# Delta layer: the input projection of a pair of blocks as seven half products, with weight sums prepared one layer earlier

**Profiler page.** One profiled execution on the slowest core, in us unless ns is written; L12 is line 12 of the kernel. 1 busy time (PEld: TensorE's weight loads), 2 busy tenths in 40 slices (PEclk: granted clock), 3 DMA queues, 4 the chain that ended last, 5 costly groups with the idle time before them and its releaser, 6 DMA issues. The chain is left out here.

```text
span 3984.7 us, 59814 instructions
## 1 busy us (share of the span) xinstructions
PE 3818.9 (96%) x23330; PEld 2661.0 (67%) x23330; DVE 2603.1 (65%) x4954; ACT 1358.6 (34%) x2905; POOL 921.7 (23%) x542
## 2 busy tenths in 40 slices
PE   8999999999999999998999999998999999999987
PEld 5565565555566666665888888887666665666644
DVE  5565666666677767774566666664356777778885
ACT  1222222222111111112333333333345555666563
POOL 0444344344123333231122222222000000000000
PEclk9999999999999999999999999998999999999999
DMA  7333343342544444335000000003201000000000
GB/s 261 140 133 144 127 146 136 117 148 106 189 155 155 133 146 147 128 108 183 25 25 28 23 28 23 20 18 104 75 25 38 32 19 25 33 19 19 19 3 30
DMA packets 199263, 342.12 MB, mean 86 GB/s; under 512 B 22277, under 2 KB 102474, under 8 KB 198858
## 3 DMA queue, kind: packets, MB, share of 16 engines
q1 hardware_dynamic: 198986, 338.26, 24.3%
HBM read 298.90 MB, written 39.33 MB: 85 GB/s over the span
## 5 line engine op out<-in xcount | busy, mean ns | idle before, releaser
L271 PE MATMUL e_ps<-arena 128*128 128x386 f32 (+1 forms) x1960 | 653.9, 487 | 4.4 <-DMA arena<-l_w_in 1.8
L271 PEld LDWEIGHTS e_ps<-arena 128*128 128x128 f32 x1960 | 364.4, 190 | 249.3 <-issue 18.9
L271 PE MATMUL o_ps<-arena 128*128 128x320 f32 x1624 | 461.4, 435 | 14.8 <-PEq L67 3.9
L1757 PE MATMUL d_ps<-hT_in,arena 128*128 128x128 f32 x3072 | 392.1, 282 | 6.6 <-ACT hT_in L1982 4.6
L271 PEld LDWEIGHTS o_ps<-arena 128*128 128x128 f32 x1624 | 300.9, 191 | 143.8 <-issue 14.7
L1757 PEld LDWEIGHTS d_ps<-hT_in,arena 128*128 128x128 f32 x3072 | 359.2, 193 | 22.2 <-ACT hT_in L1982 5.8
L2728 PE MATMUL s_ps<-s_w_out,arena 128*128 128x512 f32 x512 | 242.8, 612 | 0.0
L2523 PE MATMUL s_ps<-hT_in,arena 128*128 128x128 f32 x2016 | 234.2, 275 | 0.0
L2523 PEld LDWEIGHTS s_ps<-hT_in,arena 128*128 128x128 f32 x2016 | 230.4, 192 | 2.4 <-issue 1.4
L663 PE MATMUL e_ps<-e_w_out,e_gt 128*128 128x512 f32 x512 | 224.3, 596 | 0.0
L1204 PE MATMUL o_ps<-o_w_out,o_gt 128*128 128x512 f32 x512 | 222.3, 592 | 0.0
(11 more groups left out here) (545 smaller groups left out, 6887.2 us busy)
## 6 DMA issues: line engine op xcount, KB each, us to landing
arena<-l_w_in SPq DMA_DIRECT2D x48, 1024.0 KB, 7.8
arena<-l_w_in SPq DMA_DIRECT2D x32, 1040.0 KB, 8.3
xb<-x SPq DMA_DIRECT2D x64, 512.0 KB, 4.7
arena<-l_w_in SPq DMA_DIRECT2D x16, 1544.0 KB, 8.9
arena<-l_w_in SPq DMA_DIRECT2D x16, 1280.0 KB, 7.6
arena<-l_w_in SPq DMA_DIRECT2D x32, 504.0 KB, 6.8
arena<-l_w_in SPq DMA_DIRECT2D x16, 768.0 KB, 7.3
o_scratch<-w_ada SPq DMA_DIRECT2D x16, 768.0 KB
```

Of the source, the lines that this page charges most:

```text
L271: m = pe.matmul(bank[(g + k) % 2][:, 0:self.n], rows[:, kk * P:(kk + 1) * P], cols[:, kk, :], start=(kk == 0 and k in (0, 1, 4)), stop=(kk ...
L1757: m = pe.matmul(bank[c % 2][:, t * P:(t + 1) * P], W_in[:, k, (4 * c + t) * P:(4 * c + t + 1) * P], hT[:, k * P:(k + 1) * P], start=(k == ...
```

**Old kernel.**

| what | before |
|---|---|
| timed runs, median (lowest to highest) | 3992.34 us (3987.08 to 3994.43) |
| span of the profiled execution | 3984.7 us |
| PE, DVE, ACT, POOL busy | 3818.9, 2603.1, 1358.6, 921.7 us |
| odd layer, about | 945 to 1865 us |
| delta layer, about | 1865 to 2815 us |
| first to last step of the delta layer (start of the first product of steps 0 and 15) | 1940.8 to 2770.1 us |

**Computes.**

```python
h = rmsnorm(x, g_pre) * (1.0 + scale) + shift
proj = h @ w_in                                  # [2048, 1024] @ [1024, 3792]
qkv_a, z_a, b_a, a_a, ... = split(proj, ...)     # 1536 + 512 + 4 + 4 columns are the delta layer's
qkv = silu(causal_conv(qkv_a, conv_w))
q, k, v = split(qkv, 3);  q, k = l2norm(q), l2norm(k)
# in chunks of 64 rows: (I + L) solved, then the state is carried from chunk to chunk
v_new = u - w @ S;  o = (q * exp(gc)) @ S + attn @ v_new;  S = S * glast + kg.T @ v_new
o_a = rmsnorm(o, g_norm) * silu(z_a)
```

**Modification.** Two blocks are projected together. The rows and columns of the pair are halved (block p and half of the 1024 values on one side, half of the values and half of the columns on the other), which gives a 2x2 by 2x2 product. It is formed by seven half products with sums of the rows and sums of the weights. Column groups: 384 + 384 (twice) and 260 + 260. One unit is one 128-column tile of a half product (four matmuls), or for the 260-wide group half of one (two matmuls); a pair has 7 x (3 + 2 + 3) = 56 units, 28 in each of two steps. Products go alternately into two banks; ACT copies two of them out, DVE adds five.

The sums of weights are made by POOL in the first 12 blocks of the odd layer, in slices of 64 and 29 columns, and stored to memory. In the delta layer the weights no longer lie in SBUF: a ring of six slots is loaded for every half product.

```diff
+class Halved:
+    KINDS = ((0, 0), 3, (1, 0), 0, 1, 2, (1, 1))       # raw quarter, or number of the sum
+    UNITS = (3, 2, 3)
...
+    def load(self, eng, n):
+        group, k = divmod(n, 7)
+        g, slots = group % 3, len(self.ring)
...
+        if n >= slots:
+            eng.wait_ge(*self.made.upto(n - slots))
...
+        eng.dma_start(dst, src).then_inc(self.ring_in[n % slots].sem, 16)
...
+    def unit(self, pe, bank, n, u):
...
+        if u == 0:
+            pe.wait_ge(self.ring_in[n % len(self.ring)].sem, 16 * (n // len(self.ring) + 1))
...
+            if k == 1:
+                pe.wait_ge(*(self.added.upto(group - 1, 5) if g else self.xsum.upto(m, 2)))
+            if k == 2:
+                pe.wait_ge(*self.copied.upto(group, 1))
+            if k == 3:
+                pe.wait_ge(*self.added.upto(group, 1))
+                pe.wait_ge(*self.xdiff.upto(m, 1))
...
+        rows = (self.a11, self.s2, self.a12, self.s3, self.s1, self.a22, self.s4)[k]
...
+            for kk in range(4):
+                made = pe.matmul(to[:, u * P:(u + 1) * P], cols[:, kk * w + u * P:kk * w + (u + 1) * P],
+                                 rows[:, kk * P:(kk + 1) * P], start=opens and u == 0 and kk == 0, stop=(kk == 3),
+                                 skip_group_check=True)
...
+    def combine(self, dve, bank, group, n):
+        dve.wait_ge(*self.made.upto(7 * group + (1, 3, 4, 5, 6)[n]))
...
+        if n == 1:
+            dve.tensor_tensor(c22, c21, frm, ALU.add).then_inc(*self.added.inc())
...
@@ odd layer, SyncE
+            def load_quarters(i):
+                sp.wait_ge(*quarters_stored.before(i))
+                for hk in range(2):
+                    for hc in range(2):
+                        n, ks = 2 * hk + hc, slice(4 * hk, 4 * hk + 4)
+                        sp.dma_start(quarters[:, n, :, 0:QW], ahead.raw[:, ks, bass.ds(i * QW + hc * (QKV // 2), QW)])\
+                          .then_inc(quarters_in.sem, 16)
+                        sp.dma_start(quarters[:, n, :, QW:QW + ZW], ahead.raw[:, ks, bass.ds(i * ZSTEP + QKV + hc * ZH, ZW)])\
+                          .then_inc(quarters_in.sem, 16)
...
                 if not b.last:
                     load_ada(i)
+                if summed:
+                    load_quarters(i)
                 if not b.last_pair:
...
-                    ahead.load_weights(sp)
+                    sp.wait_ge(*quarters_stored.upto(SUM_BLOCKS - 1))
+                    for n in range(RING_EARLY):
+                        ahead.load(sp, n)
...
+                if summed:
+                    store_quarters(i)
...
@@ odd layer, GpSimd
+            def sum_quarters(i):
+                w11, w12, w21, w22 = (quarters[:, n].rearrange("p k c -> p (k c)") for n in range(4))
+                pool.wait_ge(*quarters_in.upto(i))
+                pool.tensor_tensor(w12, w12, w11, ALU.subtract).then_inc(*quarter_part.inc())
...
@@ delta layer, TensorE, ahead of the steps
-            turn_h(0)
-            for n in range(16):
...
-                project(0, n)
...
+            own.turn(pe, 0, 0, hb, bank[0:2], ident, h_ready)
+            own.turn(pe, 0, 1, hb, (bank[4], bank[6]), ident, h_ready)
+            for n, u in own.units(0):
+                own.unit(pe, bank, n, u)
...
+            for at, (n, u) in enumerate(own.units(1)[0:28]):
...
@@ delta layer, TensorE, step i (m is the pair that step i projects half of, none in steps 13 to 15)
-                pieces = list(range(16))
...
+                if m:
+                    units = own.units(m)[0:28] if opening else own.units(m)[28:]
...
                 elif b.last2:
-                    pieces = [None, None, None, (1, 0), (1, 1), (2, 0), (2, 1), (2, 2), (2, 3), (3, 0), (3, 1), (3, 2), (3, 3)]
...
+                    pieces = [(2, 2), None, (2, 3), None, (3, 0), None, (3, 1)] + [None] * 5 + [(3, 2), (3, 3)]
+                else:
+                    pieces = [None] * 12 + [(1, 0), (1, 1), (2, 0), (2, 1)]
...
                 for s in range(5):
...
-                    fill()
+                    if opening and s == 0:
+                        pe.wait_ge(*attn_ready.upto(i))
+                        own.turn(pe, m, 1, hb, (bank[4], bank[6]), ident, h_ready)
+                    fill(1)
                     pe.wait_ge(*X_ready.upto(i, s + 1))
...
-                    fill()
+                    fill(2)
...
@@ delta layer, VectorE, inside the five rounds
+                    if opening:
+                        if s == 0:
+                            own.sum_rows(dve, m)
+                        if s == 1:
+                            own.combine(dve, bank, 3 * m, 0)
...
+                    if s < 3 and not b.last:
+                        convolve(j, s + 1)
```

More of the change, by code:

```diff
@@ L136, in load, with __init__, place, width @@
         eng.dma_start(self.inv[:], inv_d).then_inc(self.loaded.sem, 16)
+class Halved:
+    KINDS = ((0, 0), 3, (1, 0), 0, 1, 2, (1, 1))
+    UNITS = (3, 2, 3)
+    def __init__(self, sem, weights, sums, ring, rows, xb):
+        self.raw, self.sums = weights.rearrange("(k p) n -> p k n", p=P), sums
+        self.ring, self.rows, self.xb = ring, rows, xb
+        self.ring_in = [Signal(sem(f"d_ring{n}")) for n in range(len(ring))]
+        self.x_in = [Signal(sem(f"d_x_in{n}")) for n in range(2)]
+    def place(self, sem, hT, second, sums, cv, zba):
+        self.a11, self.a12, self.a21, self.a22 = hT[:, 0:512], hT[:, 512:D], second[:, 0:512], second[:, 512:D]
+        self.s1, self.s2, self.s3, self.s4 = (sums[:, n, :] for n in range(4))
+        self.cv, self.zba = cv, zba
+        self.turned, self.hT_ready = Signal(sem("turned"), 4), Signal(sem("hT_ready"), 4)
+        self.xsum, self.xdiff = Signal(sem("xsum"), 2), Signal(sem("xdiff"), 2)
+        self.made, self.copied, self.added = Signal(sem("made")), Signal(sem("copied"), 2), Signal(sem("added"), 5)
+    def width(self, g):
+        return ZH if g == 1 else 384
+    def load(self, eng, n):
+        group, k = divmod(n, 7)
+        g, slots = group % 3, len(self.ring)
+        w, kind = self.width(g), self.KINDS[k]
+        if n >= slots:
+            eng.wait_ge(*self.made.upto(n - slots))
+        if isinstance(kind, tuple):
+            hk, hc = kind
+            a = QKV + hc * ZH if g == 1 else hc * (QKV // 2) + 384 * (g // 2)
+            src = self.raw[:, 4 * hk:4 * hk + 4, a:a + w]
+        else:
+            a = 0 if g == 1 else 384 * (g // 2)
+            src = self.sums[g == 1][:, kind, :, a:a + w]
+        dst = self.ring[n % slots][:, 0:4 * w].rearrange("p (k n) -> p k n", k=4)
+        eng.dma_start(dst, src).then_inc(self.ring_in[n % slots].sem, 16)
+    def load_rows(self, eng, i):
+        eng.dma_start(self.xb[:, i % 2, :], self.rows[i * P:(i + 1) * P, :]).then_inc(self.x_in[i % 2].sem, 16)
+    def turn(self, pe, m, p, hb, banks, ident, h_ready):
+        pe.wait_ge(*h_ready.upto(2 * m + p))
+        if m and p == 0:
+            pe.wait_ge(*self.copied.upto(3 * m - 1))
+            pe.wait_ge(*self.added.upto(3 * m - 1))
+        for half in range(2):
+            for k in range(4):
+                t = 4 * half + k
+                n = pe.transpose(banks[half][:, k * P:(k + 1) * P], hb[:, p, t * P:(t + 1) * P], ident[:])
+            n.then_inc(*self.turned.inc())
+    def units(self, m):
+        return [(7 * (3 * m + g) + k, u) for g in range(3) for k in range(7) for u in range(self.UNITS[g])]
+    def unit(self, pe, bank, n, u):
+        group, k = divmod(n, 7)
+        m, g = divmod(group, 3)
+        if u == 0:
+            pe.wait_ge(self.ring_in[n % len(self.ring)].sem, 16 * (n // len(self.ring) + 1))
+            if k == 0:
+                pe.wait_ge(*(self.added.upto(group - 1, 4) if g else self.hT_ready.upto(m, 2)))
+            if k == 1:
[5 more added lines that the diff above has]
+                pe.wait_ge(*self.xdiff.upto(m, 1))
+            if k == 4:
+                pe.wait_ge(*self.copied.upto(group, 2))
+            if k == 5:
+                pe.wait_ge(*self.added.upto(group, 2))
+                pe.wait_ge(*self.hT_ready.upto(m, 4))
+            if k == 6:
+                pe.wait_ge(*self.added.upto(group, 3))
+                pe.wait_ge(*self.xdiff.upto(m, 2))
+        to, w = bank[(group + k) % 2], self.width(g)
+        rows = (self.a11, self.s2, self.a12, self.s3, self.s1, self.a22, self.s4)[k]
+        cols = self.ring[n % len(self.ring)]
+        opens = k in (0, 1, 4)
+        if g == 1:
+            for kk in (2 * u, 2 * u + 1):
+                made = pe.matmul(to[:, 0:w], rows[:, kk * P:(kk + 1) * P], cols[:, kk * w:(kk + 1) * w],
+                                 start=opens and kk == 0, stop=(kk == 3), skip_group_check=True)
+        else:
+            for kk in range(4):
+                made = pe.matmul(to[:, u * P:(u + 1) * P], cols[:, kk * w + u * P:kk * w + (u + 1) * P],
+                                 rows[:, kk * P:(kk + 1) * P], start=opens and u == 0 and kk == 0, stop=(kk == 3),
```

(237 more changed lines are left out.)

327 lines of the change are left out of this document (159 added, 168 removed).

**Estimate beforehand.** PE was taken to set the pace in the delta steps, others keeping up. Terms: -64 + 13 (new waits) + 18 (ends) + 8 (odd layer) = -25 us, giving 3967 us, range 3932 to 4012.

**Outcome.** The kernel now needs 0.59% more time.

The change made the kernel slower: 4015.83 us (4014.8 to 4016.58) against 3993.31 us (3987.08 to 3994.43), ratio 1.0059, 95% interval 1.0045 to 1.0073. The forecast was 3967 us, faster.

What follows compares the result with a forecast made beforehand.

Steps and rivals of the forecast that it cites:

- The saving: Delta layer, PE: an eighth of the projection removed, 4.0 us a block, 64 us over 16 blocks, all on the path.
- VectorE's additions: Projecting steps: 15 additions per pair and two row sums, 4.7 us a step; about 1 us new PE waits each, 13 us.
- The ends: Projection ends three steps before layer's end: 13 us idle PE on step 13; 5 us on the first pair.
- the thin step of before: Thinly filled delta step in the old profile, read as 50 us with PE busy 42 us; basis for step 13's loss.
- The odd layer: Weight-sum slices add about 8,200 small packets to each of 12 blocks; late weights put at 8 us.
- The strongest rival named: Odd layer's packets at 0.069 us each make weights 6 us late in 12 blocks, 4031 us; slower overall given 0.21.

**Why the prediction was wrong.**

**Main cause.** The change is slower because VectorE's convolution, whose operands all lie in SBUF, slows to about a third of its speed beside back-to-back operations of POOL, and the change makes those trains longer: 91 of the layer's multiply-adds took over 0.5 us, against 47 before. Over the delta layer 117 of the 576 multiply-adds overlapped POOL for more than a fifth of their time and took 0.925 us on average; the other 459 took 0.342 us. Before, 130 overlapped, but took 0.564 us: POOL's trains were shorter, and in 14 of the steps one operation of POOL waited for VectorE instead (1.56 to 1.66 us for some 0.75). VectorE works in order, so the joins of the solve's second and third rounds (the subtractions that close a round), which stand behind the convolution, came late, and PE, which opens each round, waited. In the layer's steps 0 to 12 PE's work fell by 39.7 us and its idle time rose by 57.2 us. With the change's two row differences moved from POOL to VectorE and POOL's two products for the output gate held behind the convolution, the same computation took 3975.18 us instead of 4015.83 us.

The Trainium skill, "SBUF — State Buffer", section "Who interferes with whom", states that a DVE instruction with two SBUF inputs contends with a GpSimd instruction that reads SBUF, and one with at most one SBUF input does not (outside its two-port modes). The trace agrees: the join, with one input in PSUM, took 0.41 to 0.42 us with and without POOL beside it. A mask product of VectorE with both inputs in SBUF ran beside the same POOL operation in both kernels. In most steps before, it began 0.1 us ahead of POOL's and took 0.42 us, while POOL's took 1.45 us; in 13 steps after, it began 0.3 to 0.5 us behind and took 1.08 to 1.23 us, while POOL's took 1.28 us. So the one that began later was stretched.

**The saving, said to be 64 us.** An eighth of the projection was to leave PE, 4.0 us a step. It left: with POOL quiet (its gate products behind the convolution, its row differences cut to one column) and VectorE's sums and additions cut as well, PE's busy time in steps 0 to 12 was 668.6 us against 714.7 before, 3.5 us a step. The mechanism was right, the size 0.5 us a step too high. The shortfall lies in the products 260 columns wide: their records fell from 417 to 365, but cost 92.8/365 = 0.254 us each instead of 99.0/417 = 0.237; the 128-wide ones kept theirs (0.128 us). Why is not shown.

**VectorE's additions, said to cost about 1 us of new waits a step.** This is the step that failed: PE's new idle time was 57.2/13 = 4.4 us a step. The additions themselves were sized well: with POOL quiet VectorE's busy time rose by (503.0 - 446.7)/13 = 4.3 us a step, near the 4.7 us forecast, and cutting its additions and sums then shortened the 13 steps from 692.9 to 681.7 us, 0.9 us a step. What was missing is POOL. The forecast weighed VectorE's load by its average share (62% to 76%) and took durations from the kernel before as fixed; it gave the two row differences that the change adds to POOL no cost, and POOL, at 172.5 us in 700 us, was read as having room, not as something that stops VectorE. Of the 4.4 us, 2.8 went when POOL was kept quiet (idle PE 59.6 to 23.8 us in the 13 steps), 0.8 more when VectorE's added work was cut too (to 13.1 us), and 0.8 stayed. The 13 steps took 734.6 us, with POOL quiet 692.9 us: 41.7 us, more than the whole loss.

**The ends, said to lose 13 us on step 13 and 5 us on the first pair.** About right: idle PE grew by 14.1 us on step 13, the first without a projection of the delta layer (0.2 to 14.3 us), and by 5.1 us ahead of step 0 (8.8 to 13.9 us). In time, the approach to step 0 grew by 26.4 us, steps 13 and 14 shrank by 12.9 us together, step 15 and the sparse layer by 3.2 us: 10.3 us in all, where the forecast's 18 us less the eighth of the three blocks that are projected there (12 us) is 6 us. One reading under it was loose: the thin step of before was said to take 50 us, which is the length of the window that was read; from its first product to the next step's it took 56.4 us.

**The odd layer, said to cost 8 us, and feared at 72 us.** The delta layer's first product came at 1865.2 instead of 1863.3 us, 1.9 us later; in the six other changed kernels, with the same odd layer, it came at 1863.4 to 1868.8 us. An added packet cost (57.1% - 42.7%) x 16 x 800 us / 99,060 = 0.019 us; the bound used in the forecast, from the mean packet of before, was 0.069 us. The strongest rival named was the wrong one.

The sum, then: way to the layer 1.9, ends 10.3, steps 17.5 us make 29.7 us, and the profiled spans differ by 29.8 us (4014.5 to 3984.7).

**What to carry to other kernels.**

Before work is given to POOL because it is idle, look at what VectorE does in that stretch: here an operation with two SBUF inputs took nearly three times as long beside a train of POOL operations (0.925 against 0.342 us), and in an in-order queue the lateness falls on whatever stands behind it. Read durations by overlap and not by their mean, and check the round and not the share: VectorE, busy for 73% of these steps, was still late at one or two joins of each step. A wait of POOL on the end of VectorE's long stretch (here one line, 20 us) is a cheap trial. Moving only the row differences back to VectorE gained nothing (4016.73 us); both edits together gained 41 us.

**What the runs showed of the hardware that was not expected.**

- Taking work off VectorE made its next operations slower: with the sums of rows cut, the first convolution tap took 7.01 instead of 6.19 us, since it met all of POOL's train. Cutting VectorE's sums and additions alone gained 20 us, not the 46 to 66 us expected.
- Waits of about 2 us at the joins were followed in some steps by 3.4 us at half the granted clock (1.2 instead of 2.4 GHz). In the kernel with the row differences moved to VectorE and POOL's gate products left where they were, this came in seven of the steps 0 to 12, which took 1.4 to 1.6 us longer than their like; that is about what the shorter first tap had given in the six opening steps (58.4 to 56.5 us).
- The added packets of 116 and 256 bytes were much cheaper than the mean packet of before: 0.019 against 0.069 us of an engine's time.
- Inside a train of POOL operations one multiply-add of VectorE passed for each of them: 0.81 us beside a 128x256 operation of 0.77 us, 1.35 us beside a 128x512 one of 1.31 us, 0.34 us alone.
